# Other segment sizes, and a table of which engine adds which V row, in a transformer block with expert retrieval

**Profile.** How to read it: one execution, slowest core, us unless ns; L and a number is a source line. 1 busy time by engine, 2 the same in 40 slices (tenths; PEclk the granted TensorE clock), 3 DMA queues, 4 the chain that set the end, 5 groups by cost and what they waited for, 6 DMA issues and landing times.

```text
span 3905.3 us, 34535 instructions
## 1 busy us (share of the span) xinstructions
PE 2952.6 (76%) x11088; PEld 1914.5 (49%) x11088; DVE 2599.4 (67%) x5405; ACT 890.5 (23%) x1936; POOL 2305.0 (59%) x2052
## 2 busy tenths in 40 slices
PE   8989889878777778778887778767676776756556
PEld 6877557646544446446553446544343343413113
DVE  1243564786667866787666876787767767875764
ACT  2332331131222321131222321121122211121111
POOL 0013453466676766556675776557776767675773
PEclk9989999989988989889988999988888887878767
DMA  6567887889999999989998999989999999998996
GB/s 227 205 223 283 302 302 280 332 329 404 362 381 398 367 374 366 357 319 407 383 379 352 382 391 374 366 311 411 411 396 381 399 411 411 411 374 317 383 364 242
DMA packets 342549, 1373.44 MB, mean 352 GB/s; under 512 B 38737, under 2 KB 40657, under 8 KB 309730
## 3 DMA queue, kind: packets, MB, share of 16 engines
q0 software_dynamic: 294912, 1073.87, 71.8%
q1 hardware_dynamic: 47458, 297.36, 19.6%
HBM read 1362.69 MB, written 8.39 MB: 351 GB/s over the span
## 4 chain that ended last, share of the span: by engine, by line
PE 34%; issue 17%; POOL 16%; DMA 8%; DVE 6%; ACT 5%; another core or an unknown queue 2%; ACTq 0%; DVEq 0%; POOLq 0%
PE bank L470 13%; PE ysum L654 12%; POOL vbuf L416 9%; POOL ubuf L416 8%; PE bank L479 7%; DMA vbuf<-in_v,idx 7%; DMA ubuf<-in_u,idx 2%; DVE ubuf L1111 2%; ACT diag L864 1%; DVE acc L1137 1%; PE bank L535 1%; PE bank L619 0%; DVE lidx L959 0%; PE bank L642 0%
## 5 line engine op out<-in xcount | busy, mean ns | idle before, releaser
L654 PE MATMUL ysum<-vbuf,diag 128*128 128x512 f32 x2048 | 1210.6, 729 | 830.3 <-DMA vbuf<-in_v,idx 394.0
L416 POOL DMA_INDIRECT ubuf<-in_u,idx x1024 | 1155.5, 1128 | 1130.1 <-DVE ubuf L1111 623.1
L1111 DVE SCALAR_TENSOR_TENSOR ubuf<-ubuf,hbuf 128x1024 f32<-128x1024 f32 x1024 | 1245.7, 1221 | 322.4 <-DMA ubuf<-in_u,idx 266.3
L416 POOL DMA_INDIRECT vbuf<-in_v,idx x1024 | 1149.3, 1122 | 424.2 <-issue 296.1
L654 PEld LDWEIGHTS ysum<-vbuf,diag 128*128 128x128 f32 x2048 | 417.5, 222 | 1473.0 <-issue 996.9
L1137 DVE SCALAR_TENSOR_TENSOR acc<-vbuf,dots,acc 128x1024 f32<-128x1024 f32 x504 | 643.5, 1277 | 70.6 <-DMA vbuf<-in_v,idx 57.4
L470 PE MATMUL bank<-hT,slab 128*128 128x256 f32 (+1 forms) x3680 | 671.6, 342 | 7.8 <-DMA slab<-in_slabs 6.9
L470 PEld LDWEIGHTS bank<-hT,slab 128*128 128x128 f32 x3680 | 602.0, 195 | 117.4 <-issue 56.2
L479 PE MATMUL bank<-slab,hT 128*128 128x256 f32 x1408 | 314.6, 382 | 0.7 <-ACT rE L680 0.4
L479 PEld LDWEIGHTS bank<-slab,hT 128*128 128x128 f32 x1408 | 270.4, 192 | 59.0 <-issue 23.8
L864 ACT ACTIVATE diag<-ident,dots 128x128 f32<-128x128 f32 x512 | 187.7, 393 | 323.6 <-PE ysum L654 200.0
(11 more groups left out here) (152 smaller groups left out, 2233.7 us busy)
## 6 DMA issues: line engine op xcount, KB each, us to landing
slab<-in_slabs SPq DMA_DIRECT2D x255, 1024.0 KB
ubuf<-in_u,idx POOLq DMA_INDIRECT x1024
vbuf<-in_v,idx POOLq DMA_INDIRECT x1024
rX<-in_x SPq DMA_DIRECT2D x6, 1024.0 KB
hbuf<-x_d SPq DMA_DIRECT2D x8, 512.0 KB
tX<-x_d SPq DMA_DIRECT2D x8, 512.0 KB, 11.0
out<-tX SPq DMA_DIRECT2D x8, 512.0 KB
x_d<-rX SPq DMA_DIRECT2D x3, 1024.0 KB, 4.3
```

What stands on the lines that cost most here:

```text
L416: nc.gpsimd.indirect_dma_start(out=dst, out_offset=None, in_=rows, in_offset=bass.IndirectOffsetOnAxis(ap=idx[:, b, k:k + 1], axis=0)).the ...
L654: ins = mm(ysum[:, c, :], diag[:, m % DS, :], vbuf[:, at % VS, c * 512:c * 512 + 512], start=(within == 0), stop=(within == UEND // NTILE ...
L1111: v.scalar_tensor_tensor(out=row, in0=row, scalar=1.0, in1=hbuf[:, i % 2, :], op0=ALU.mult, op1=ALU.mult, accum_out=dots[:, g % 3, k:k + 1 ...
```

**Starting point.**

| | before |
|---|---|
| time, median of 3 | 3911.93 us (3897.56 to 3925.13) |
| the profiled execution | 3907.12 us, its span 3905.3 us |
| granted TensorE clock, mean | 0.896 |
| busy: PE / DVE / ACT / POOL | 76% / 67% / 23% / 59% |
| DMA moved | 1373.44 MB, 352 GB/s over the span |
| of that, the gathers | 1073.87 MB, 71.8% of 16 engines' span |
| chain that ended last | PE 34%, issue 17%, POOL 16%, DMA 8%, DVE 6%, ACT 5% |

**Computes.**

```python
def peer_ffn(h, w_q, sub_keys, u_tab, v_tab):
    q = (h @ w_q).reshape(Bb, S, PEER_HEADS, 2, PEER_HALF)
    scores = jnp.einsum('bshpd,pnd->bshpn', q, sub_keys).astype(f32)
    vals, idx = lax.top_k(scores, PEER_TOPK)
    cand = vals[..., 0, :, None] + vals[..., 1, None, :]
    ...
    top_vals, pos = lax.top_k(cand, PEER_TOPK)
    eidx = jnp.take_along_axis(cidx, pos, axis=-1)
    gates = jax.nn.softmax(top_vals, axis=-1)
    ...
        u = jnp.take(u_tab, e, axis=0)
        act = jax.nn.gelu(jnp.einsum('td,thkd->thk', xt, u).astype(f32))
        vv = jnp.take(v_tab, e, axis=0)
        return jnp.einsum('thk,thkd->td', (g * act).astype(xt.dtype), vv)

def reference(...):
    h = rmsnorm(x, norm_mix[i])
    proj = h @ w_in[i]
    ...
    x = x + (g_gla * y_gla + g_swa * y_swa) @ w_out[i]
    x = x + peer_ffn(rmsnorm(x, norm_ffn[i]), peer_wq[i], peer_subkeys[i], peer_u[i], peer_v[i])
    ple_gate = jax.nn.sigmoid((rmsnorm(x, norm_ple[i]) @ w_ple_gate[i]).astype(jnp.float32)).astype(x.dtype)
    x = x + ple_gate * (p[i] @ w_ple_proj[i])
    return rmsnorm(x, norm_final)
```

**Change tried.** The five segments hold 1, 1, 2, 2 and 2 tiles instead of 1, 2, 2, 2 and 1; the table `HOSTED`, not changed, names segments. A table `ON_PE` says for each tile which of a head's 16 V rows TensorE adds: none in tile 0, the odd ones in tiles 1 to 6, all in tile 7. Running counts (`PE_UPTO`, `DVE_UPTO`) replace the fixed halves in the waits, and a tile's end adds `acc` and `ysum` only where they were used.

```diff
@@ -30,7 +30,7 @@
 LOW = -3.0e38
 
 
-SEGS = (1, 2, 2, 2, 1)
+SEGS = (1, 1, 2, 2, 2)
 NSEG = len(SEGS)
 TT = max(SEGS)
 SEG = TT * P
@@ -49,6 +49,21 @@
 UEND = NHEAD * STEPS
 VEND = UEND + VLAG
 AHEAD = 2 * STEPS
+
+
+ODD = tuple(range(1, TOPK, 2))
+ON_PE = [(), ODD, ODD, ODD, ODD, ODD, ODD, tuple(range(TOPK))]
+ROWS = UEND * 2
+IS_PE = [at % TOPK in ON_PE[at // (NH * TOPK)] for at in range(ROWS)]
+
+PE_UPTO, DVE_UPTO = [0], [0]
+for _at in range(ROWS):
+    PE_UPTO.append(PE_UPTO[-1] + IS_PE[_at])
+    DVE_UPTO.append(DVE_UPTO[-1] + (not IS_PE[_at]))
+
+X2_STEPS = [0]
+for _p in ON_PE:
+    X2_STEPS.append(X2_STEPS[-1] + (len(_p) > 0) + (len(_p) < TOPK))
 
 
 HOSTED = {2: 0, 3: 1, 4: 2}
@@ -430,7 +445,10 @@
                     if n >= VLAG:
                         g, k = divmod(at, TOPK)
                         if at >= VS:
-                            pool.wait_ge(v_used_pe if k % 2 else v_used_dve, (at - VS) // 2 + 1)
+                            if IS_PE[at - VS]:
+                                pool.wait_ge(v_used_pe, PE_UPTO[at - VS + 1])
+                            else:
+                                pool.wait_ge(v_used_dve, DVE_UPTO[at - VS + 1])
                         gather(a["v"], vbuf[:, at % VS, :], g % 4, k, v_in[at % VS])
 
         @block.tensor
@@ -643,23 +661,25 @@
                                        start=(k == 0), stop=(k == 1))
                             m.then_inc(bank_full, 1)
 
-            def add_row(m):
-                at = 2 * m + 1
-                i, within = divmod(m, UEND // NTILE)
-                if within == 0 and i:
+            def add_row(at):
+                i, within = divmod(at, NH * TOPK)
+                m = PE_UPTO[at]
+                first, last = PE_UPTO[i * NH * TOPK], PE_UPTO[(i + 1) * NH * TOPK] - 1
+                if m == first and i:
                     pe.wait_ge(x2_done, i)
                 pe.wait_ge(diag_done, m + 1)
                 pe.wait_ge(v_in[at % VS], (at // VS + 1) * 16)
                 for c in range(2):
                     ins = mm(ysum[:, c, :], diag[:, m % DS, :], vbuf[:, at % VS, c * 512:c * 512 + 512],
-                             start=(within == 0), stop=(within == UEND // NTILE - 1))
+                             start=(m == first), stop=(m == last))
                 ins.then_inc(v_used_pe, 1)
 
             pe.wait_ge(const_in, CONST_READY)
             pe.wait_ge(setup, SETUP)
             for n in range(FIRST, LAST + 1):
-                if VLAG <= n < VEND:
-                    add_row(n - VLAG)
+                for at in (2 * (n - VLAG), 2 * (n - VLAG) + 1):
+                    if VLAG <= n < VEND and IS_PE[at]:
+                        add_row(at)
                 for s, name in AT_STEP.get(n, []):
                     stage(s, name)
                     assert used.n == USES_END[s, name], (s, name)
@@ -856,8 +876,9 @@
                 act.wait_ge(u_used, (g + 1) * TOPK)
                 fn(dots[:, g % 3, :], dots[:, g % 3, :], ACT.Gelu_apprx_tanh).then_inc(gelu_done, 1)
 
-            def diagonal(m):
-                g, k = divmod(2 * m + 1, TOPK)
+            def diagonal(at):
+                g, k = divmod(at, TOPK)
+                m = PE_UPTO[at]
                 act.wait_ge(wts_step, 2 * (g + 1))
                 if m >= DS:
                     act.wait_ge(v_used_pe, m - DS + 1)
@@ -874,8 +895,9 @@
                 for s, name in AT_STEP.get(n, []):
                     stage(s, name)
                     assert used.n == USES_END[s, name], (s, name)
-                if VLAG <= n + 1 < VEND:
-                    diagonal(n + 1 - VLAG)
+                for at in (2 * (n + 1 - VLAG), 2 * (n + 1 - VLAG) + 1):
+                    if VLAG <= n + 1 < VEND and IS_PE[at]:
+                        diagonal(at)
 
         @block.vector
         def _(dve):
@@ -1079,8 +1101,8 @@
                 dve.wait_ge(topk_step, TK * (m + 1))
                 if m >= 4:
 
-                    dve.wait_ge(v_used_pe, (m - 3) * STEPS)
-                    dve.wait_ge(v_used_dve, (m - 3) * STEPS)
+                    dve.wait_ge(v_used_pe, PE_UPTO[(m - 3) * TOPK])
+                    dve.wait_ge(v_used_dve, DVE_UPTO[(m - 3) * TOPK])
                 v.scalar_tensor_tensor(out=idx[:, m % 4, :], in0=picked[:, 0, :], scalar=float(NK),
                                        in1=picked[:, 1, :], op0=ALU.mult, op1=ALU.add).then_inc(idx_ready, 1)
 
@@ -1105,7 +1127,7 @@
                 if at % (NH * TOPK) == 0:
                     dve.wait_ge(h_ready, i + 1)
                 if g >= 3 and k == 0:
-                    dve.wait_ge(diag_done, (g - 2) * STEPS)
+                    dve.wait_ge(diag_done, PE_UPTO[(g - 2) * TOPK])
                 dve.wait_ge(u_in[at % US], (at // US + 1) * 16)
                 row = ubuf[:, at % US, :]
                 v.scalar_tensor_tensor(out=row, in0=row, scalar=1.0, in1=hbuf[:, i % 2, :], op0=ALU.mult, op1=ALU.mult,
@@ -1119,19 +1141,19 @@
                 v.scalar_tensor_tensor(out=dots[:, g % 3, :], in0=dots[:, g % 3, :], scalar=ginv[:, g % 2, :],
                                        in1=gexp[:, g % 4, :], op0=ALU.mult, op1=ALU.mult).then_inc(wts_step, 1)
 
-            def add_row(m):
-                at = 2 * m
+            def add_row(at):
                 g, k = divmod(at, TOPK)
-                i, within = divmod(m, UEND // NTILE)
-                if k == 0:
-                    dve.wait_ge(wts_step, 2 * (g + 1))
+                i = g // NH
+                m = DVE_UPTO[at]
+                first = DVE_UPTO[i * NH * TOPK]
+                dve.wait_ge(wts_step, 2 * (g + 1))
                 if m:
                     dve.wait_ge(v_used_dve, m)
-                if within == 0 and i:
+                if m == first and i:
                     dve.wait_ge(x2_done, i)
                 dve.wait_ge(v_in[at % VS], (at // VS + 1) * 16)
                 weight = dots[:, g % 3, k:k + 1]
-                if within == 0:
+                if m == first:
                     ins = v.tensor_scalar(acc[:], vbuf[:, at % VS, :], weight, None, ALU.mult)
                 else:
                     ins = v.scalar_tensor_tensor(out=acc[:], in0=vbuf[:, at % VS, :], scalar=weight, in1=acc[:],
@@ -1139,15 +1161,20 @@
                 ins.then_inc(v_used_dve, 1)
 
             def second_residual(i):
-                last = (i + 1) * (UEND // NTILE)
-                dve.wait_ge(v_used_dve, last)
+                last = (i + 1) * NH * TOPK
                 dve.wait_ge(tX_in[i % 2], 16 * (i // 2 + 1))
                 row = tX[:, i % 2, :]
-                v.tensor_tensor(row, row, acc[:], ALU.add).then_inc(x2_step, 1)
-                dve.wait_ge(v_used_pe, last)
-                dve.wait_ge(x2_step, i + 1)
                 halves = row.rearrange("p (c n) -> p c n", c=2)
-                v.tensor_tensor(halves, halves, ysum[:], ALU.add).then_inc(x2_done, 1)
+                if DVE_UPTO[last] > DVE_UPTO[last - NH * TOPK]:
+                    dve.wait_ge(v_used_dve, DVE_UPTO[last])
+                    v.tensor_tensor(row, row, acc[:], ALU.add).then_inc(x2_step, 1)
+                if PE_UPTO[last] > PE_UPTO[last - NH * TOPK]:
+                    dve.wait_ge(v_used_pe, PE_UPTO[last])
+                    if X2_STEPS[i + 1] > 1:
+                        dve.wait_ge(x2_step, X2_STEPS[i + 1] - 1)
+                    v.tensor_tensor(halves, halves, ysum[:], ALU.add).then_inc(x2_step, 1)
+                dve.wait_ge(x2_step, X2_STEPS[i + 1])
+                dve.sem_inc(x2_done, 1)
 
             v.memset(eps[:], EPS).then_inc(setup, 1)
             v.memset(aT[:], 1.0).then_inc(setup, 1)
@@ -1162,8 +1189,9 @@
                     if 0 <= n < UEND:
                         dot(2 * n + at)
                     topk_at(n, at)
-                if VLAG <= n < VEND:
-                    add_row(n - VLAG)
+                for at in (2 * (n - VLAG), 2 * (n - VLAG) + 1):
+                    if VLAG <= n < VEND and not IS_PE[at]:
+                        add_row(at)
                 for s, name in AT_STEP.get(n - 1, []):
                     if has_vector_part(s, name):
                         stage(s, name)
```

**Predicted.** Gather traffic was taken as the main bound, DMA engines 96 to 98% busy after tile 0. 3912 us before, +14 for the tiles, +27 tail, +5 tile 7's V rows gave about 3,960 us, range 3,855 to 4,030.

**Outcome.** The edit cost 1.3% of the run time.

| | before | after |
|---|---|---|
| time, median | 3906.26 us (4 runs, 3897.56 to 3925.13) | 3958.55 us (4 runs, 3952.2 to 3970.72) |
| ratio, 95% interval | | 1.0131 (1.0084 to 1.0178): slower |
| span of the profiled execution | 3905.3 us | 3955.5 us |
| granted TensorE clock, mean | 0.896 | 0.889 |
| busy: PE / DVE / ACT / POOL | 76% / 67% / 23% / 59% | 74% / 66% / 23% / 59% |

The account below looks back on a forecast made before the run.

Parts of the forecast that it names:

- main step: Tiles 0 and 1: tile 0 becomes DMA-bound, 100 us saved, but the loss mostly moves one tile on, to tile 1.
- the last two tiles: Tiles 6 and 7, which have no front: 280 MB, 705 us together.
- The forecast for tile 1: Tile 1, alone over a two-tile front: TensorE's front 411 us, tail, V rows and waits for diagonals, 585 us.
- Tile 0: Tile 0, with a one-tile front and its V rows on VectorE: DMA-bound at 540 us, 100 saved.
- One step on the way: Tile 0: TensorE's busy time falls from 548 to about 205 us.
- For these rows: Tile 7's V rows, all on TensorE: 1.85 us each at 2.4 GHz, 3.75 at 1.2 GHz; perhaps +5 us.
- The tail: Exposed tail at the end: two tiles, gate matmuls about 33 instead of 16.8 us, with ScalarE and VectorE passes about +27.
- Terms set to nothing: Tiles 2 to 5 do what 1 to 4 did (418 + 1350 us); the sum has no term for the start.

**Why the prediction was right in its sum, and where a step failed.**

The time was forecast as 3,960 us, slower by 1.2%, and is 3958.55, slower by 1.3%. The direction came with a right main step: the loss that a front causes in a tile that hosts it alone does not go, but moves from tile 0 to tile 1. But one term of the sum, the last two tiles, was too small by some 60 us, and errors the other way made up for it, so that a total within 2 us is luck.

1. **Main cause: the place of the fronts.** With the new segments alone, V rows shared by halves as before, the kernel took 4012.28 us, 2.6% more than before. One tile hosts a two-tile front alone in either kernel, tile 0 before and tile 1 after; what moved is the one-tile front, from tiles 5 and 6 to tile 0. So two tiles in place of one are now drawn out by a front of their own, 543 and 570 us (1.94 and 2.24 us for each gather) against 643 for one (2.30), while tiles 5 and 6 had needed 1.58 us for each gather under their front. The two-tile front makes tile 1 570 us long at 316 GB/s of DMA, where tile 1 had taken 418 us at 380. That the V rows which TensorE adds beside it are part of the reason was shown by giving all of them to VectorE in tile 1 too: tile 1 fell to 505 us and the kernel from 3958.55 to 3905.37 us. The forecast for tile 1 was 585 us.

2. **The same move saved almost nothing where the front was taken away, and this step of the prediction failed.** It held that tiles 6 and 7, free of a front, would be bound by the DMA engines and take 705 us together. They took 768 (763 from the last add of tile 5 to that of tile 7). Tiles 5 and 6 before had hosted a one-tile front and needed 800 us for the two, at 401 GB/s and a DMA share of 1.01; tile 6 without a front, with the two-tile tail of a segment inside it, needed 420 us at 344 GB/s. GpSimd was busy issuing: 1.2 us per gather and 0.3 us before it, 388 of the 420 us. With half of the bytes of each V row left out in these two tiles, they took 760 us in the one run made. So a front in the last tiles was nearly free, because the gathers could not come faster without it, and a front over tile 0 or tile 1 is not. The prediction divided 280 MB by a rate near 400 GB/s that the trace had shown only where slab loads, which SyncE issues, added their bytes to the gathers'; the two tiles moved 268 MB, at 344 and 354 GB/s. Tile 7 of the kernel before, with no front, had run at 352 GB/s.

3. **Tile 0.** Forecast 540 us, DMA-bound, and took 543 at 391 GB/s and a DMA share of 0.99. The gain has two sources, told apart by the runs: with the segments alone the last add of tile 0 ended 77 us earlier than before (851 against 928 us), and moving its V rows to VectorE gave 38 more (813). With the old segments that same move made tile 0 72 us shorter. One step on the way was wrong and did no harm. The prediction put TensorE's work in tile 0 at some 205 us, half of a two-tile front, and TensorE was busy 353 us (granted clock 0.81), in 1984 matmuls where the two-tile front before had taken 1949 beside its V rows: a front of half the tokens is not half the work. Part of the gain shows at the very start, where the third six gathers of U came at 280 us instead of 327. VectorE, which frees the U buffers, waited there for the front's matmuls, 31.4 us in one piece before (first line: total us, times, longest) and 4.8 after (second line):

```profile
DVE state L904 <- PE wide L487: 31.4, 1, 31.4
DVE state L926 <- PE wide L505: 4.8, 1, 4.8
```

4. **The table is a gain on either set of segments.** The table of V rows alone, on the old segments, took 3846.22 us, 1.8% less than before; on the new ones it takes 54 us off 4012.28. The prediction priced the two parts together and so did not show that they pull opposite ways. Most of the table's effect is in tile 0. In tile 7, all V rows on TensorE made 345 us between the last adds against 355 with half of them. Fewer adds on VectorE let the gathers go a little faster (GpSimd 250.56 against 266.65 us busy), and the last rows paid part of it back: in the last 43 us of tile 7 the DMA moved 263 GB/s against 319 with the halves, while TensorE alone added up the rest, busy 38.8 of 43 us. For these rows the prediction had allowed 5 us, for a part of them at the 1.2 GHz level; the granted clock was 0.92 in tile 7, and a V row of four matmuls took 255.8 us / 514 x 4 = 2.0 us.

5. **The tail.** Forecast +27 us for two tiles instead of one, its gate matmuls 33 us; measured 63 against 38 us, so +25, with 29.5 us of gate matmuls.

6. **Terms set to nothing.** The four tiles under two-tile fronts, two tiles for each, took 1740 us instead of 1768, and the start, up to the second six gathers of U, took 272 us instead of 284; the first six begin at 238 us in both kernels. Between them these 40 us, and 15 us of tile 1, hid what point 2 tells of. Their reasons were not tested. The plan of steps fits both: a front begins ten steps before the tiles that host it, so a lighter one runs beside the start, and none beside the last ten steps of tile 5.

Sum by the two traces: -12 (start) + 65 (tiles 0, 1, 6, 7 against 0, 5, 6, 7) - 28 (the four between) + 25 (tail) = +50 us.

**What to carry to other kernels.**

Work that streams beside a transfer-bound stage should lie where that stage has slack. Here the last tiles were paced by GpSimd's issue of the gathers, which left room on TensorE and on the DMA engines (344 GB/s without a front, 401 with one at the same pace of gathers), and a one-tile front beside two tiles cost almost nothing there; beside tile 0 alone the same front filled the DMA, at 391 GB/s, and drew each gather out to 1.94 us. A rate of GB/s from a stretch in which two queues feed the DMA engines is no rate for one of them alone. Where a change has two parts, forecast each by itself: here the table alone made -1.8%, the segments alone +2.6%, and both +1.3%.

**What the runs showed of the hardware.**

An indirect gather of 128 rows can take GpSimd longer while VectorE works. In tiles 6 and 7 of the changed kernel 99 gathers ran while no VectorE instruction did, and each of them took 0.93 to 0.94 us; the other 391 took 1.20 on average. In tile 6, with VectorE busy 288 of 420 us, most of it in multiplies and adds that read two operands from SBUF (157.7 + 81.9 us), the mean was 1.2 us, and single ones went up to 1.99. The timeline of GpSimd in the changed kernel, in tile 6 and at the end of tile 7 (start us, us):

```profile
3439.31 1.93 POOL L431 DMA_INDIRECT vbuf<-in_v,idx  x1 [0.30 <-issue]
3441.54 0.94 POOL L431 DMA_INDIRECT ubuf<-in_u,idx  x1 [0.30 <-issue]
...
3446.78 1.23 POOL L431 DMA_INDIRECT ubuf<-in_u,idx  x1 [0.30 <-issue]
3448.31 1.31 POOL L431 DMA_INDIRECT ubuf<-in_u,idx  x1 [0.30 <-issue]
...
3873.93 0.94 POOL L431 DMA_INDIRECT vbuf<-in_v,idx  x1 [0.79 <-issue]
```

With 0.524 MB per gather (128 rows of 4 KB), 1.5 us for each make some 350 GB/s, and tile 6 moved 344. The Trainium skill, SBUF — State Buffer, section "Who interferes with whom", states that a VectorE instruction with two SBUF inputs contends with a GpSimd instruction that reads SBUF. These rows agree in direction; that it is this contention, and not another, was not isolated by a run. The Trainium skill, DMA: Bandwidth & Descriptors, section "Anatomy of one DMA — SWDGE (gpsimd) path", calls the generation of descriptors a small, variable part of a transfer's fixed cost; for gathers issued one behind the other the measured 1.2 + 0.3 us decide, and set the pace of two tiles here.
